# A 31-tap depthwise convolution on TensorE: from diagonal blocks on 128 channels to full blocks on 32 channels by 4 phases

**Profiler page.** How to read it: one execution, slowest core, us unless ns; L and a number is a source line. 1 busy time by engine, 2 the same in 40 slices (tenths; PEclk the granted TensorE clock), 3 DMA queues, 4 the chain that set the end, 5 groups by cost and what they waited for, 6 DMA issues and landing times.

```text
span 965.4 us, 14125 instructions; the slowest of 8 cores (959.2 to 965.4 us)
## 1 busy us (share of the span) xinstructions
PE 872.3 (90%) x4852; PEld 471.4 (49%) x4852; DVE 437.9 (45%) x641; ACT 439.1 (45%) x649; POOL 171.2 (18%) x226
## 2 busy tenths in 40 slices
PE   1254999999999999599999999999999999999995
PEld 0121555555455554255555555555555555555553
DVE  9144345354651734435722555225732366325213
ACT  2074565837648574478331562236530573323201
POOL 8229013111120401202200130001200021002100
PEclk9675999999999999799999999999999999999998
DMA  8915488899796899437824587255944479246152
GB/s 239 272 51 101 63 152 93 133 156 130 110 163 127 121 133 282 164 125 231 299 90 166 178 255 272 93 188 173 302 161 174 152 217 307 90 174 205 52 210 75
DMA packets 55812, 161.23 MB, mean 167 GB/s; under 512 B 4544, under 2 KB 40768, under 8 KB 43456
## 3 DMA queue, kind: packets, MB, share of 16 engines
q1 hardware_dynamic: 48080, 137.83, 44.7%
q0 software_dynamic: 7664, 22.51, 19.7%
HBM read 165.40 MB, written 34.22 MB: 207 GB/s over the span
## 4 chain that ended last, share of the span: by engine, by line
PE 72%; DMA 11%; DVE 5%; ACT 4%; SPq 4%; issue 2%; POOL 2%; DVEq 0%; ACTq 0%; POOLq 0%
PE ps L495 22%; PE ps L474 20%; PE ps L375 9%; PE ps L316 8%; DMA r<-xT 8%; PE ps L395 6%; PE ps L303 3%; PE ps L350 2%; SPq L1258 2%; DMA r<-yc_spill 2%; DVE ti L873 2%; POOL r L1151 1%; POOL r L1192 1%; DMA yc_spill<-r 1%; ACT mb L581 1%
## 5 line engine op out<-in xcount | busy, mean ns | idle before, releaser
L495 PE MATMUL ps<-r 128*128 128x424 bf16 (+1 forms) x1280 | 231.9, 342 | 3.8 <-DVE r L1103 3.8
L474 PE MATMUL ps<-hn,r 128*128 128x424 bf16 (+1 forms) x1280 | 233.8, 342 | 0.4 <-ACT hn L659 0.3
L495 PEld LDWEIGHTS ps<-r 128*128 128x128 bf16 x1280 | 125.0, 98 | 108.0 <-issue 5.4
L474 PEld LDWEIGHTS ps<-hn,r 128*128 128x128 bf16 x1280 | 124.7, 98 | 104.2 <-issue 1.7
L784 ACT ACTIVATE r<-ps 128x424 f32<-128x424 f32 (+1 forms) x160 | 81.3, 521 | 119.3 <-PE ps L474 102.4
L1103 DVE TENSOR_TENSOR r<-r 128x424 bf16<-128x424 f32 (+1 forms) x120 | 80.4, 680 | 104.1 <-ACT r L784 104.0
L316 PE MATMUL ps<-hn,r 128*128 128x424 bf16 (+1 forms) x640 | 121.2, 347 | 5.5 <-DVE hn L944 5.5
L1241 POOL TENSOR_TENSOR r<-r 128x424 bf16<-128x424 f32 (+1 forms) x40 | 43.1, 1078 | 450.6 <-ACT r L784 450.6
L375 PE MATMUL ps<-r 128*128 128x424 bf16 (+2 forms) x620 | 114.9, 346 | 0.0
L316 PEld LDWEIGHTS ps<-hn,r 128*128 128x128 bf16 x640 | 63.4, 99 | 59.4 <-issue 9.4
L375 PEld LDWEIGHTS ps<-r 128*128 128x128 bf16 x620 | 60.6, 98 | 53.1 <-issue 1.4
(11 more groups left out here) (116 smaller groups left out, 799.0 us busy)
## 6 DMA issues: line engine op xcount, KB each, us to landing
r<-wup_b SPq DMA_DIRECT2D x40, 1024.0 KB, 7.1
r<-wdn_b SPq DMA_DIRECT2D x40, 1024.0 KB, 5.9
xall<-xT SPq DMA_DIRECT2D x6, 1696.0 KB, 23.2
wup_b<-w_up POOLq DMA_DIRECT2D x8, 1024.0 KB, 15.8
wdn_b<-w_dn POOLq DMA_DIRECT2D x8, 1024.0 KB, 17.4
xall<-xT SPq DMA_DIRECT2D x4, 1680.0 KB, 18.0
yT<-xall SPq DMA_DIRECT2D x3, 1696.0 KB, 11.6
r<-w_in_b SPq DMA_DIRECT2D x4, 768.0 KB, 24.0
```

The costliest lines, as they stand in the source:

```text
L474: ins = e.matmul(b[:, :n], lhsT=wu[U % 4][:, k, mi * 128:(mi + 1) * 128], rhs=hn[:, k, :n], start=(k == 0), stop=(k == 7))
L495: ins = e.matmul(b[:, :n], lhsT=wd[U % 3][:, k, :], rhs=hT[:, k, :n], start=(k == 0), stop=(k == 31))
```

**Old kernel.**

- time, median of 3 (lowest, highest): 971.12 us (964.8, 971.27)
- profiled execution, span of the slowest core: 965.4 us
- spans of the 8 cores: 959.2 to 965.4 us
- mean granted TensorE clock, core 1: 0.963
- TensorE busy (4852 matmuls): 872.3 us, 90%
- VectorE, ScalarE, GpSimd busy: 437.9, 439.1, 171.2 us
- software DMA queue (the weight casts among it): 7664 packets, 22.51 MB, 19.7% of 16 engines' span
- hardware DMA queue: 48080 packets, 137.83 MB, 44.7%

**Reference program.**

```python
def _layer(x, conv_state, h_state, dw_state, ...):
    hn = _rmsnorm(x, norm_mix)
    z = hn @ w_in                                  # 1024 -> 2048
    xr, gate, glu_v, glu_g = jnp.split(z, ...)     # 512 each
    xr_c, new_conv = _causal_dwconv(xr, conv_state, rnn_conv_w, rnn_conv_b)   # 4 taps
    hr, new_h = _rglru(xr_c, h_state, ...)         # gates, exp, sqrt, scan over time
    y_rnn = hr * jax.nn.gelu(gate)
    v = glu_v * jax.nn.sigmoid(glu_g)
    vc, new_dw = _causal_dwconv(v, dw_state, dw_w, dw_b)                      # 31 taps, 512 channels
    y_conv = jax.nn.silu(_layernorm(vc, ln_conv_g, ln_conv_b))
    mix = jnp.concatenate([_rmsnorm(y_rnn, out_norm_rnn), _rmsnorm(y_conv, out_norm_conv)], axis=-1)
    x = x + mix @ w_out
    hm = _rmsnorm(x, norm_mlp)
    x = x + jnp.square(jax.nn.relu(hm @ w_up)) @ w_down                       # 1024 -> 4096 -> 1024
    return x, new_conv, new_h, new_dw
```

**Modification.** The GLU output is written in four phases (frame t goes to phase t mod 4), and 16 DMAs per chunk from SBUF to SBUF, the turns, bring it into a layout of 32 channels by 4 phases on the partitions, 16 such groups for the 512 channels. The convolution is then 9 matmuls per group with full weights of 128 x 128, over columns that stand for 4 frames each. It is run in two spans of 314 and 222 columns for the whole of the core's frames. GpSimd builds the 144 weight blocks from a table of taps. LayerNorm and RMSNorm statistics are taken group by group in two PSUM banks (6 and 7) kept for this; the other tiles of the front share six banks. The result goes to DRAM in the new layout, comes back per chunk, and GpSimd puts it back in order of time. Prefix jobs 0 to 2 are done ahead of the first main chunk, jobs 3 to 5 beside chunks 0 to 2, and chunks 3 and 4 are mixed with the convolution of the first span. The halo of 48 frames ahead of the main frames, projected by itself before, is now 32 frames that are part of chunk 0.

```diff
+TAPS = 31
+SHIFTS = 9
+HC = HALO // 4
+VC_SMP = HC + MAIN // 4
+VCOLS = VC_SMP + HC + SMP // 4
+OCOLS = VCOLS - HC
+SUP = [(0, 314), (314, OCOLS - 314)]
...
+            def dwconv(S, gs):
+                o, n = SUP[S]
+                for g in gs:
+                    b = bank("dw", S, g)
+                    if g == 0:
+                        e.wait_ge(d_vt, 256 * (3 if S == 0 else NM))
+                    if S == 0:
+                        e.wait_ge(g_wph, g + 1)
+                    for d in range(SHIFTS):
+                        ins = e.matmul(b[:, :n], lhsT=Wph[:, g * SHIFTS + d, :], rhs=VP[:, g, HC + o - d:HC + o - d + n], start=(d == 0), stop=(d == SHIFTS - 1))
+                    ins.then_inc(p_dw, 1)
+            def ln_tiles(S, gs):
+                n = SUP[S][1]
+                for g in gs:
+                    if g == 0 and S == 1:
+                        e.wait_ge(a_lrk, 1)
+                        e.wait_ge(v_var, 1)
+                    e.wait_ge(v_vcb, 16 * S + g + 1)
+                    e.matmul(ps[6][:, :n], lhsT=onesP[:], rhs=ring_v(S, 0, g % 4), start=(g == 0), stop=(g == 15))
+                    e.wait_ge(a_sqc, 16 * S + g + 1)
+                    e.matmul(ps[7][:, :n], lhsT=onesP[:], rhs=ring_v(S, 1, g % 4), start=(g == 0), stop=(g == 15)).then_inc(p_lt, 1)
...
-            def dwconv(c, js):
-                n = padded(c, 30)
-                e.wait_ge(g_tv, c + 1)
-                for j in js:
-                    b = bank("dw", c, j)
-                    e.wait_ge(v_glu, 4 * (c + 1) + j + 1)
-                    for k in range(31):
-                        ins = e.matmul(b[:, :n], lhsT=Ddw[:, j * 31 + k, :], rhs=vb[:, j, k:k + n], start=(k == 0), stop=(k == 30))
-                    ins.then_inc(p_dw, 1)
...
+            e.wait_ge(d_xp[1], 16)
+            stat_p(1)
             xr_p(1)
             e.wait_ge(d_wg, 16)
             gates(0)
+            for r in (1, 2):
+                conv4(r)
+                stat_p(r + 1)
+                xr_p(r + 1)
+                gates(r)
             stat_h(0)
-            stat_h(1)
-            for i in range(NM):
-                r = i + 1
-                if i > 0:
-                    conv4(r)
-                if i == NM - 1:
-                    ln_stats(i - 1)
-                xr_h(i)
+            for i in range(3):
+                r = i + EARLY
+                conv4(r)
                 if i == 0:
                     e.wait_ge(a_wb, 4)
                     e.wait_ge(v_wb, 4)
-                    glu_h(0)
-                    conv4(r)
-                for j in range(4):
-                    glu_h(i + 1, [j])
-                    gates(r, [j])
+                glu_h(i)
+                gates(r)
+                if i == 0:
+                    stat_p(4)
                 gate_h(i)
-                if i > 0:
-                    rms_c(i - 1)
-                if i + 2 < NP:
-                    stat_p(i + 2)
+                xr_h(i)
+                stat_h(i + 1)
                 if i == 0:
-                    e.wait_ge(v_ddw, 1)
-                    e.wait_ge(g_ddw, 1)
-                dwconv(i, [0])
-                if i + 1 < NM:
-                    stat_h(i + 2)
-                dwconv(i, [1, 2, 3])
-                if i + 2 < NP:
-                    xr_p(i + 2)
-                if i == NM - 1:
-                    conv4(6)
+                    xr_p(4)
+            dwconv(0, range(0, 4))
+            ln_tiles(0, [0, 1])
+            glu_h(3)
+            ln_tiles(0, [2, 3])
+            dwconv(0, range(4, 8))
+            ln_tiles(0, [4, 5])
+            gate_h(3)
+            ln_tiles(0, [6, 7])
+            dwconv(0, range(8, 12))
+            stat_h(4)
+            ln_tiles(0, [8, 9])
+            xr_h(3)
+            ln_tiles(0, [10, 11])
+            dwconv(0, range(12, 16))
+            ln_tiles(0, [12, 13])
+            glu_h(4, [0])
+            ln_tiles(0, [14, 15])
+            glu_h(4, [1, 2, 3])
+            xr_h(4)
+            gate_h(4)
+            rms_c0()
+            for g in range(16):
+                dwconv(1, [g])
+                if g == 7:
                     rms_r(0)
-                if i != NM - 2:
-                    ln_stats(i)
+                if g == 3:
+                    ln_tiles(1, [0])
+                if g > 3:
+                    ln_tiles(1, [g - 3])
+            ln_tiles(1, [13])
+            conv4(6)
+            ln_tiles(1, [14, 15])
...
+            for r in range(EARLY):
                 for j in range(4):
-                    glu_tanh(i + 1, j)
-                    if i > 0:
-                        silu(i - 1, j)
+                    conv_bias(r, j)
+                rstd_p(r + 1)
+                tables(SET_EXP)
+                if r == 0:
+                    e.wait_ge(v_ini, 2)
+                    e.wait_ge(v_sqp, 1)
+                for j in range(4):
                     gate_tanh(r, j)
-                if i > 0:
-                    square_yc(i - 1)
+                for j in range(4):
+                    exp_a(r, j)
+                if r == 1:
+                    fold_wb(4)
+                if r == 2:
+                    fold_wb(6)
+                    fold_wb(7)
...
+            def glu(c, j):
+                e.wait_ge(a_tg, 4 * c + j + 1)
+                e.wait_ge(p_glu, 8 * c + 2 * j + 2)
+                b = bank_of("zv", c, j)
+                if j == 0 and c > 0:
+                    e.wait_ge(d_vt, 256 * c)
+                if c == NM - 1:
+                    if j == 0:
...
+                for o, n, s in phase_pieces(c):
+                    ins = e.scalar_tensor_tensor(out=VN[:, 4 * j:4 * j + 4, s:s + n // 4].rearrange("p q s -> p s q"),
+                                                 in0=tg[j % 2][:, o:o + n].rearrange("p (s q) -> p s q", q=4), scalar=1.0,
+                                                 in1=b[:, o:o + n].rearrange("p (s q) -> p s q", q=4), op0=ALU.add, op1=ALU.mult)
                 ins.then_inc(v_glu, 1)
...
+            def build_wph(g0, g1):
+                for g in range(g0, g1):
+                    if g == 0:
+                        e.wait_ge(g_taps, 1)
+                        e.wait_ge(v_wa, 8)
+                        e.wait_ge(v_wb, 4)
+                        e.wait_ge(a_wb, 4)
+                    m = 4 * SHIFTS
+                    e.tensor_tensor(out=Wph[:, g * SHIFTS:(g + 1) * SHIFTS, :].rearrange("p a (b c) -> p (a b) c", b=4),
+                                    in0=ident[:, 128:160].unsqueeze(1).broadcast_to([128, m, 32]),
+                                    in1=taps[:, g * m:(g + 1) * m].unsqueeze(2).broadcast_to([128, m, 32]), op=ALU.mult).then_inc(g_wph, 1)
...
+            def mix_c(c):
+                w = MCH[c][1] // 4
+                e.wait_ge(d_lyc, 16 * (c + 1) if c < NM - 1 else 16 * (NM + 1))
+                e.wait_ge(p_out, 8 * c) if c > 0 else e.wait_ge(p_dw, 32)
+                e.tensor_copy(out=mix[:, 4:8, :4 * w].rearrange("p j (s q) -> p j s q", q=4),
+                              in_=ycl[:, :, :w].rearrange("p (j q) s -> p j s q", j=4)).then_inc(g_mix, 1)
...
+            for i in range(3):
+                r = i + EARLY
+                build_wph(4 + 4 * i, 7 + 4 * i)
+                cast_weights(2)
                 square_a(r)
-                cast_weights(1)
-                if i == 3:
-                    e.wait_ge(p_xrp, 4 * NP)
-                    for k in range(2):
...
+            def turn(c):
+                col, w = phase_cols(c)
+                e.wait_ge(v_glu, 4 * c + 4)
+                for i in range(4):
+                    for q in range(4):
+                        e.dma_start(out=VP[32 * q:32 * q + 32, i:16:4, col:col + w],
+                                    in_=VN[32 * i:32 * i + 32, q:16:4, 0:w]).then_inc(d_vt, 16)
+            def spill_y(S, b):
+                o, n = SUP[S]
+                e.wait_ge(v_yc, 16 * S + 4 * b + 4)
+                for q in range(4):
+                    e.dma_start(out=yc_d.rearrange("(i c) (j q) s -> j q c i s", i=4, j=4)[b, q][:, :, o:o + n],
+                                in_=y_out(S, b)[32 * q:32 * q + 32]).then_inc(d_syc, 16)
             def load_xr(c):
                 c0, n = MCH[c]
```

More of the change, by code:

```diff
@@ L112, in build_program @@
         rc_t = sb("rc_t", [128, NX], F32)
[L113 to L117, removed]
+        hn = sb("hn", [128, 8, NH], BF16)
+        XB = 8 * NH
+        YS = 1792
+        xall = sb("xall", [128, 2 * XB + YS], F32)
+        xb = [xall[:, i * XB:(i + 1) * XB].rearrange("p (a b) -> p a b", a=8) for i in range(2)]
+        ysf = xall[:, 2 * XB:2 * XB + YS].bitcast(BF16)
+        ysv = lambda a, b: ysf[:, 0:a * b].rearrange("p (a b) -> p a b", a=a)
+        ys = ysv(8, NX)
+        R_BYTES = 113472
         r1 = sb("r1", [128, R_BYTES // 2], BF16)
@@ L128, in view @@
             return ap
[L131 to L140, removed]
@@ L280, in build_program, with bank_at @@
         tile_at = {key: t for t, (key, _) in enumerate(tiles)}
```

(193 more changed lines are left out.)

754 lines of the change are left out of this document (374 added, 380 removed).

**Outcome.** The kernel now needs 4.8% more time.

The changed kernel is slower. Its undisturbed runs took 1009.8 to 1023.5 us against 964.8 to 971.3 us of the kernel before; the ratio is 1.048, with a 95% interval of 1.039 to 1.058.

A forecast was written before the change was run, and what follows sets the result against it. It took TensorE to bound the front only in part, with DMA engines nearly full, and what follows to be TensorE-bound. 81 - 15 - 12 - 20 = 34 us earlier, so from 971 us it gave 936 us, range 908 to 972.

The forecast's parts named there:

- 81 us of TensorE work leave the front: Front: old tap matmuls hold TensorE 114.9 us, the new convolution an estimated 33 us, so about 81 us leave.
- 47 us are given back there: Front: losses set against the saving, 15 us for prefix jobs, 12 us for three loops, 20 us for waits.
- 33 us were estimated: Front, new convolution: 144 matmuls of 314 and 144 of 222 columns, at the old rate per column, take 33 us.
- The statistics over channels, said to give nothing back: Front: 64 statistics matmuls replace 40 on about the same number of columns, so no TensorE time comes back.
- 20 us on waits for turns and small pieces: Front, full DMA engines: turns in 2,048 pieces per chunk, and spill and reload in small pieces, cost 20 us.
- The three prefix jobs ahead: Front's start: three jobs of some 20 us run one behind the other, delaying the first GLU; cost about 15 us.
- some 30 were expected: Front's start: the first GLU starts near 120 us and not near 90.
- Three loops at 4 us lost each: Front: without long tap blocks hiding the next chunk's normalising, ScalarE sets the pace; about 4 us per loop, 12 us.
- What follows stays bound by TensorE: Behind the first output projection: the rest stays bound by TensorE, so the 34 us gained ahead of it carry through.
- the wait before the output projection would stay as it was: Before the first output projection, which begins at 400.36 us: the wait there should stay about as it is.
- the promised 34: First output projection: comes 34 us earlier, from 81 - 15 - 12 - 20.
- The strongest way to the other side: Front: turns of 40 us beside weight casts hold GLUs and convolution, some 100 us of waits, 990 us; slower overall 0.12.

**Why the prediction was wrong.**

It said 936 us, some 34 us less than before (its own sum, 34 off 971, gives 937), on the ground that 81 us of TensorE work leave the front, the stage ahead of the MLP, and 47 us are given back there. The kernel took 46 us more than before, by the means of the undisturbed times.

**The main cause of the slowdown, which no term of the sum named, is the work that the change gave to GpSimd.** These are 16 groups of weight blocks to build beside the main chunks' chains, and one copy per chunk that puts the convolution result in order of time, four of the five in the MLP stage. With most of this work left out (in the changed kernel with 2 of 16 weight casts) the time fell from 996 to 961 us, 35 us. It costs in two ways. In the front, VectorE is slow beside it: four normalising steps of chunk 0 took 11.15 us and not 3.96, four scans 9.41 us and not 4.01. The first up-projection came 16 us earlier without that work, and TensorE's waits for normalised tiles fell from 12.2 to 1.6 us. In the MLP stage, 18 us shorter without the copies, the larger part is GpSimd's own lateness: it squares the last ReLU tile of a chunk behind the copy, and TensorE's waits for this tile fell from 25.6 to 14.1 us, those for VectorE's tiles only from 3.5 to 0.6 us. The Trainium skill (SBUF — State Buffer, SBUF: two separate sides) says that VectorE and GpSimd share a pair of ports as an exclusive lock, held for the whole instruction, when the VectorE step has two inputs in SBUF and the GpSimd step reads SBUF. The trace agrees in kind: the normalising steps and the scans have such inputs and slowed. The GLU steps of the last chunk read one input from PSUM, and they took 2.06 and 2.07 us beside GpSimd's fp32 work and 2.03 us behind it.

**The work removed was priced nearly right, and what it is worth was not.** The 620 diagonal matmuls took 114.9 us and the 288 full ones 38.9 us, where 33 us were estimated: 76 us saved, not 81. But TensorE's busy time in the front fell by only 51 us, and its idle time rose from 79 to 144 us. The granted clock in the front was 0.84 in place of 0.92, and the 800 projection matmuls took 169.1 us and not 149.9. The statistics over channels, said to give nothing back, gave some 9 us: their 64 matmuls took 18.2 us, and the 40 that they replace come to 9 us at the old rate of 17.0 us for 76. So the front was not bound by TensorE once the long tap blocks, which had hidden the chains over ScalarE, VectorE and the DMAs, were gone.

**The GLU in four phases was not priced at all.** The prediction counted its DMAs and not the VectorE step that writes the phases: 24 steps took 40.1 us and not 12.1. Written contiguously, they took 12.0 us, and the time fell from 961 to about 948 us, 13 us. Both forms read their inputs contiguously, so the scattered write, each element into another row of 232 bytes, is what raised a step from 0.52 to 1.85 us. The Trainium skill (SBUF — State Buffer, Door 1: The DMA port swizzle) says that accesses are at full speed while they stay within a line of 16 bytes in SBUF, and that each one that crosses to a new line pays a penalty. The run agrees in direction, as here every write leaves its line.

**"20 us on waits for turns and small pieces" was near for the gross cost, and its mechanism right.** A turn, 16 small DMAs, held the sync queue for 10.2 us where no cast was under way, for 26.9 and 41.4 us beside the casts in the changed kernel, and for 111 us behind twelve of them. The reload of the recurrence's input (xr) behind it kept TensorE waiting 24.2 us, and putting it ahead did not help, because it then stood 19.38 us in the queue itself. Cutting the casts from 16 to 2 gave the changed kernel 20 us. But the kernel before gained 12 us by the same cut, so the contention tells the two apart by 8 us only, with an uncertainty as large. The Trainium skill (DMA: Bandwidth & Descriptors, Queues, rings and completion order) says that each DMA engine goes round between the queues it has work for, a packet of several descriptors at a time. By that rule many small pieces beside large casts get a small part of the engines, and the turns' times agree with that direction.

**The three prefix jobs ahead: 15 us were allowed.** The first GLU step came at 130.7 us and at 105.5 before, 25 us later, where some 30 were expected. What this costs at the end was not tried.

**Three loops at 4 us lost each was too low.** With the casts moved behind the loops (a loop is one round with a main chunk and a job of the recurrence), turns began at 138, 189, 234 and 278 us, and TensorE stood idle 9 to 11 us in each of the three loops between them. Part of it is the slow VectorE: in the kernel with few casts the same three loops took 140 us, and 130 us with GpSimd's work left out too. Part is a chain of table load, exp, square, statistics and normalising that nothing hides: in the changed kernel TensorE waited 26.3 us for x to be squared (14.4 us with few casts) and 6.3 us for normalised tiles.

**"What follows stays bound by TensorE" failed.** The MLP stage took 579 us and not 549. In the changed kernel 13 us of this lie in the first chunk (67.7 us from its first up-projection to the released down-projection, 55.1 before), since the reload of the convolution result comes behind the spill of the second span and GpSimd waits for it. With the copy moved behind the last ReLU tile, the wait moved to the reload of the GELU'd gate, and the stage stayed at 579 us. Of the other 17 us, 12 lie in the three stretches up to the last copy (3 to 5 us each), where a copy falls beside VectorE's scans and ahead of GpSimd's last ReLU tile, and 5 lie behind the last copy, where no run shows the reason. That the wait before the output projection would stay as it was held fairly well: 7.6 us on GpSimd's copy in place of 4.7 us on the reload.

**What stays open.** With all three taken away (14 casts, GpSimd's work, phases in the GLU) the kernel took about 948 us, and the kernel before with the same 2 casts 957 us. So even then the 76 us of removed TensorE work are worth about 10 us, and some 25 us of the promised 34 stay with no run that gives them back. The front ends 29 us earlier (374 against 403 us), and the MLP stage gives 21 us of it back, 11.0 us of them in one wait on GpSimd for the late reload. How the other front losses divide between the early prefix jobs, the loops and the clock was not tried. The weight blocks and the copies were left out in one run and are told apart by the traces only, and so are the slow VectorE and GpSimd's own lateness.

The strongest way to the other side that the prediction named, turns of 40 us each, did occur for one turn. It was the wrong one for the price: most of the loss lies with GpSimd's added work (35 us) and the scattered write of the GLU (13 us).

**To carry to other kernels.**

A fast matmul form is worth only what TensorE's work hides or bounds at that place: look at which chains the old blocks covered, and price these chains bare. New work for GpSimd is not free when VectorE is on the chain beside it, or when GpSimd itself has a later tile that TensorE waits for. A layout that VectorE writes with each element in another row costs more than three times the plain step here. Both must be terms of the sum. Small DMAs that something waits for should not be issued while large casts are under way, but cut the casts in the kernel before as well, before the contention is blamed for the difference.

**What the runs showed of the hardware.**

- Sixteen small SBUF-to-SBUF DMAs held the sync queue for 10.2 us with no casts beside them and up to 111.14 us behind twelve casts issued by GpSimd. It shows as the issuing queue standing still, not as a long DMA.
- Four scans of 416 columns took VectorE 4.01 us alone and 9.41 us beside GpSimd's multiplications; four normalising steps 3.96 us alone and 11.15 us beside them.
- GLU steps of 364 and 64 columns, with one input in PSUM, took 2.06 and 2.07 us a pair beside GpSimd's fp32 work and 2.03 us behind it. The 16 wider ones never had GpSimd's vector work beside them.
- A GLU step took 1.85 us where each bf16 element was written to another row of 232 bytes than the last, and 0.52 us where they were written contiguously, with contiguous reads in both.
- The granted clock was 0.62 in 200:250, a mean between the two levels of 1.2 and 2.4 GHz, where TensorE worked 17.95 of 50 us; in 300:350 of the same run it was busy throughout and had 1.00.
